# The entry of a second mixer: the norm's factor put on results, and the projection walked by chunks

## The diff under test

The sums, `kv` and `w_dq` change places and forms. VectorE writes `XNK` (gain only) right behind each addition to `X`, and `XM` (gain only) behind all of these. TensorE runs `kv` first, chunk by chunk over all four tiles, then the sums of squares, then `w_dq` in four banks that `kv` does not use, with the latent's sums ahead of its last tile. The norm's factor `RTK` is multiplied into the results when they leave the banks, by VectorE.

```diff
@@ TensorE
-            norm(2)
             for s in range(4):
                 full("kv", 0, s)
+            for k, c in enumerate(CHUNK_ORDER):
+                pe.wait_ge(xn_ready, XN_KV + k + 1)
+                if k == 0:
+                    pe.wait_ge(x_ready, 4)
+                for s in range(4):
+                    mm = pe.matmul(ps[KV_BANK[s]][:, 0:TOK], raw[s][:, c * P:(c + 1) * P], XNK[:, c, :],
+                                   start=k == 0, stop=k == DC - 1)
+                    if k == DC - 1:
+                        mm.then_inc(proj_done, 1)
+            norm(2)
+            for t in range(4):
+                full("w_dq", 0, t)
+                if t == 3:
+                    pe.wait_ge(kv_free, 1)
+                    norm(3)
                 for c in range(DC):
-                    pe.wait_ge(xn_ready, XN_KV + c + 1)
-                    mm = pe.matmul(ps[s][:, 0:TOK], raw[s][:, c * P:(c + 1) * P], XNK[:, c, :],
+                    if t == 0:
+                        pe.wait_ge(xn_ready, XN_MIX1 + c + 1)
+                    mm = pe.matmul(ps[DQ_BANK[t]][:, 0:TOK], raw[t][:, c * P:(c + 1) * P], XM[:, c, :],
                                    start=c == 0, stop=c == DC - 1)
                 mm.then_inc(proj_done, 1)
-            norm(3)
-            pe.wait_ge(kv_free, 1)
-            project("w_dq", XM, come=(xn_ready, XN_MIX1))
+            pe.wait_ge(proj_evac, EVAC["w_dq"] + 1)
             pe.wait_ge(ct_ready, 1)
@@ ScalarE
             square(2, X, lambda c: act.wait_ge(x_ready, c + 1), load_mla, order=CHUNK_ORDER)
-            for s in range(LC):
-                act.wait_ge(proj_done, PLAIN["kv"] + s + 1)
-                ins = act.activation(CR[:, s, :], ps[s][:, 0:TOK], ACT.Copy)
-                if s == LC - 1:
-                    link(ins)
-            act.wait_ge(xn_ready, XN_MIX1 + DC)
-            square(3, CR, lambda c: None)
-            evacuate("w_dq", lambda k, s: act.activation(at_chunk(CQ, k), ps[s][:, 0:TOK], ACT.Copy))
+            square(3, CR, lambda c: act.wait_ge(cr_ready, c + 1))
+            square(4, CQ, lambda c: act.wait_ge(proj_evac, EVAC["w_dq"] + c + 1))
@@ VectorE, end of the first layer
                 for k, c in enumerate(CHUNK_ORDER):
                     dve.wait_ge(y_turned, DC * l + k + 1)
                     dve.tensor_tensor(X[:, c, :], X[:, c, :], ps[CHUNK_BANK[k]][:, 0:TOK], ALU.add).then_inc(x_ready, 1)
-                dve.wait_ge(x_ready, DC * (l + 1))
+                    if k:
+                        gained(XNK, CHUNK_ORDER[k - 1], G_KV, k)
+                gained(XNK, CHUNK_ORDER[DC - 1], G_KV, DC)
@@ VectorE, second mixer
-            inv_rms(2, D)
-            scaled(XNK, X, G_KV, DC, xn_ready)
-            scaled(XM, X, G_MIX1, DC, xn_ready)
-
+            for c in range(DC):
+                dve.tensor_scalar(XM[:, c, :], X[:, c, :], gains[:, G_MIX1 + c:G_MIX1 + c + 1], None, ALU.mult)\
+                    .then_inc(xn_ready, 1)
+            inv_rms(2, D, RTK)
+
+            dve.wait_ge(proj_done, PLAIN["kv"] + 4)
+            for s in range(LC):
+                dve.tensor_tensor(CR[:, s, :], ps[KV_BANK[s]][:, 0:TOK], RTK[:], ALU.mult).then_inc(cr_ready, 1)
...
+            def latent_queries(t):
+
+                dve.wait_ge(proj_done, PLAIN["w_dq"] + t + 1)
+                dve.tensor_tensor(CQ[:, t, :], ps[DQ_BANK[t]][:, 0:TOK], RTK[:], ALU.mult).then_inc(proj_evac, 1)
+
+            for t in range(3):
+                latent_queries(t)
             inv_rms(3, LAT)
             scaled(CT, CR, G_CKV, LC).then_inc(ct_ready, 1)
-            ones_for(4)
+            latent_queries(3)
             inv_rms(4, QLORA)
@@ banks
+SUM_BANK = (7, 7, 0, 7, 7, 7)
+KV_BANK = (1, 2, 3, 7)
+DQ_BANK = (4, 5, 6, 0)
```

More of the change, by code:

```diff
@@ L149, in build @@
         RV = at("RV", HL + 2720, [P, TOK])
+        RTK = at("RTK", HL + 3008, [P, TOK])
         SQF = at("SQF", NX, [P, DC, TOK])
@@ L249, in build @@
         M4 = M3 + 6144
-        XNK = at("XNK", M4, [P, DC, TOK])
+        XNK = at("XNK", M2, [P, DC, TOK])
         KN = at("KN", M4, [P, HEADS // 2, SEQ])
@@ L309, in build @@
             "k_done", "k_evac", "vv_done", "vv_evac", "ao_ready", "ot_done"))
+        cr_ready = sem("cr_ready")
         y_fin, qs_ready, kv_free = sem("y_fin"), sem("qs_ready"), sem("kv_free")
@@ L406, in norm_chunk @@
                 if c == 0:
-                    pe.wait_ge(ones_ready, k + 1)
+                    pe.wait_ge(ones_ready, ONES_AT[k])
                 pe.wait_ge(sq_ready, N_BEFORE[k] + c + 1)
@@ L410, in norm_chunk @@
                 one, sq = (onesF, SQF) if k in FFN_NORMS else (ones, SQ)
-                mm = pe.matmul(ps[7][:, 0:TOK], one[:], sq[:, c, :], start=c == 0, stop=last)
+                mm = pe.matmul(ps[SUM_BANK[k]][:, 0:TOK], one[:], sq[:, c, :], start=c == 0, stop=last)
                 if last:
@@ L692, in _ @@
                     pe.wait_ge(k_evac, t - 1)
+                else:
+                    pe.wait_ge(proj_evac, EVAC["w_dq"] + 2 + t)
                 out = ps[5 + t % 2]
@@ L1130, in _ @@
             act.activation(CN[:], ps[4][0:NSAMP, 0:LAT], ACT.Copy).then_inc(cn_ready, 1)
-            square(4, CQ, lambda c: act.wait_ge(proj_evac, EVAC["w_dq"] + 4))
             act.wait_ge(ct_ready, 1)
@@ L1241, in ones_for, with inv_rms @@
                 dve.memset((onesF if k in FFN_NORMS else ones)[:], 1.0).then_inc(ones_ready, 1)
-            def inv_rms(k, width):
-                rt, rv = (RTF, RVF) if k in FFN_NORMS else (RT, RV)
+            def inv_rms(k, width, out=None):
+                rt, rv = (RTF, RVF) if k in FFN_NORMS else (out or RT, RV)
                 dve.wait_ge(ss_done, k + 1)
-                dve.tensor_scalar(rv[:], ps[7][:, 0:TOK], 1.0 / width, EPS, ALU.mult, ALU.add).then_inc(ms_ready, 1)
+                dve.tensor_scalar(rv[:], ps[SUM_BANK[k]][:, 0:TOK], 1.0 / width, EPS, ALU.mult, ALU.add).then_inc(ms_ready, 1)
                 dve.wait_ge(sqrt_ready, k + 1)
@@ L1542, in experts, with gained @@
                     dve.tensor_copy(YT[:, 1, half * 512:(half + 1) * 512], ps[5 + 2 * half][:]).then_inc(yt_dve, 1)
-                ones_for((2, 6)[l])
+                ones_for(2)
+                def gained(dst, c, gain, ready):
+                    dve.wait_ge(x_ready, ready)
+                    dve.tensor_scalar(dst[:, c, :], X[:, c, :], gains[:, gain + c:gain + c + 1], None, ALU.mult)\
+                        .then_inc(xn_ready, 1)
                 for k, c in enumerate(CHUNK_ORDER):
@@ L1656, in _ @@
             experts(0)
-            inv_rms(2, D)
-            scaled(XNK, X, G_KV, DC, xn_ready)
-            scaled(XM, X, G_MIX1, DC, xn_ready)
-            dve.wait_ge(mla_in, 16 * MLA_LOADS)
[L1664 to L1670, removed]
+            for c in range(DC):
+                dve.tensor_scalar(XM[:, c, :], X[:, c, :], gains[:, G_MIX1 + c:G_MIX1 + c + 1], None, ALU.mult)\
+                    .then_inc(xn_ready, 1)
+            inv_rms(2, D, RTK)
+            dve.wait_ge(proj_done, PLAIN["kv"] + 4)
+            for s in range(LC):
+                dve.tensor_tensor(CR[:, s, :], ps[KV_BANK[s]][:, 0:TOK], RTK[:], ALU.mult).then_inc(cr_ready, 1)
+            dve.wait_ge(mla_in, 16 * MLA_LOADS)
+            dve.tensor_tensor(KR[:], ps[KV_BANK[2]][:, 0:TOK], COS[:], ALU.mult)
+            link(dve.tensor_tensor(KT[:], ps[KV_BANK[3]][:, 0:TOK], SIN[:], ALU.mult))
+            dve.wait_ge(cr_ready, LC)
+            link(dve.tensor_tensor(KR[:], KR[:], KT[:], ALU.add))
+            dve.tensor_tensor(KR[:], KR[:], RTK[:], ALU.mult).then_inc(kr_ready, 1)
             dve.wait_ge(kr_ready, 1)
             dve.memset(stat[:, 0, 3, 7:8], 0.0).then_inc(kv_free, 1)
-            ones_for(3)
+            def latent_queries(t):
[3 more added lines that the diff above has]
+                latent_queries(t)
             inv_rms(3, LAT)
             scaled(CT, CR, G_CKV, LC).then_inc(ct_ready, 1)
-            ones_for(4)
+            latent_queries(3)
             inv_rms(4, QLORA)
+            dve.wait_ge(proj_evac, EVAC["w_dq"] + 4)
             scaled(CQN, CQ, G_Q, QC, xn_ready)
@@ L1876 @@
 N_CHUNKS = [8, 8, 8, LC, QC, 8, 8]
+ONES_AT = (1, 2, 3, 3, 3, 4)
+SUM_BANK = (7, 7, 0, 7, 7, 7)
+KV_BANK = (1, 2, 3, 7)
+DQ_BANK = (4, 5, 6, 0)
 N_BEFORE = [sum(N_CHUNKS[:k]) for k in range(7)]
```

## The computation

```python
def rmsnorm(x, g):
    return x * rsqrt(mean(x * x, axis=-1) + 1e-6) * g

def shared_kv(h, pos, kv_norm, w_dkv, ckv_norm, w_kr):
    hn = rmsnorm(h, kv_norm)
    c = rmsnorm(hn @ w_dkv, ckv_norm)          # 1024 -> 256
    kr = rope(hn @ w_kr, pos)                  # 1024 -> 32
    return c, kr

def mla_queries(x_n, pos, w_dq, q_norm, w_uq, w_uk):   # x_n = rmsnorm(h, ln_mix[1])
    q = rmsnorm(x_n @ w_dq, q_norm) @ w_uq     # 1024 -> 512 -> 16 heads * 96
    ...
```

## Baseline

| what | us |
|---|---|
| median of 3 runs | 2028.94 (2028.82 to 2029.34) |
| the profiled execution's own time | 2030.47 |
| its span | 2028.7 |
| TensorE busy in the span | 1981.5 (98%), mean granted clock 0.99 |
| last turn and first matmul of the sums of squares | 951.76 and 951.91, sums take 4.13 |
| first matmul of the keys behind `w_dq` (its end of stage) | 1002.58 |
| `w_uq`, first half, 64 matmuls at the full clock | 15.76 |
| granted clock, 952 to 956 / 960 to 964 / 979 to 981 / 983 to 985 | 1.00 / 0.50 / 1.00 / 0.50 |
| GB/s of the DMA engines, 964 to 970 / 970 to 976 / 976 to 980 / 983 to 985 | 400 / 395 / 406 / 35 |

### Its profile

One profiled execution on the slowest core, in us unless ns is written; L12 is line 12 of the kernel. 1 busy time (PEld: TensorE's weight loads), 2 busy tenths in 40 slices (PEclk: granted clock), 3 DMA queues, 4 the chain that ended last, 5 costly groups with the idle time before them and its releaser, 6 DMA issues.

```text
span 2028.7 us, 38831 instructions
## 1 busy us (share of the span) xinstructions
PE 1981.5 (98%) x11872; PEld 1721.5 (85%) x11872; DVE 1465.9 (72%) x3413; ACT 995.5 (49%) x2066; POOL 893.4 (44%) x743
## 2 busy tenths in 40 slices
PE   7999999999999999998998999999999999999998
PEld 5799999999998888887665599999999998888886
DVE  5545995888878877886205245995888878877887
ACT  2445557444455555554114245557444455555554
POOL 1056998766662212220000056998777662211220
PEclk9999999999999999999989999999999999999999
DMA  4354555444459988886826054555444458888884
GB/s 165 128 177 145 180 184 183 148 144 139 142 190 315 312 289 272 297 290 211 305 86 208 30 171 143 186 181 181 147 143 145 145 183 304 308 302 268 293 295 149
DMA packets 118468, 410.00 MB, mean 202 GB/s; under 512 B 14786, under 2 KB 15970, under 8 KB 117634
## 3 DMA queue, kind: packets, MB, share of 16 engines
q1 hardware_dynamic: 95664, 333.75, 47.1%
q0 software_dynamic: 18432, 67.12, 11.2%
q10 hardware_dynamic: 4306, 8.34, 1.2%
HBM read 407.37 MB, written 1.66 MB: 202 GB/s over the span
## 4 chain that ended last, share of the span: by engine, by line
PE 60%; issue 24%; POOL 15%; POOLq 0%; ACT 0%; DVE 0%; ACTq 0%; DVEq 0%
PE ps L578 32%; POOL lo L1812 14%; PE ps L539 12%; PE ps L541 6%; PE ps L552 6%; PE ps L466 1%; PE ps L467 1%; PE ps L468 1%; POOLq L1811 0%; POOL SQ L1788 0%; ACT rows L1061 0%; POOLq L1816 0%; DVE XT L1518 0%; PE ps L609 0%; ACT hi L916 0%
## 5 line engine op out<-in xcount | busy, mean ns | idle before, releaser
L1812 POOL TENSOR_TENSOR lo<-raw,hi 128x512 fp32r<-128x512 f32 x576 | 741.2, 1290 | 461.3 <-ACT hi L916 422.5
L916 ACT ACTIVATE hi<-raw 128x512 fp32r<-128x512 f32 x1088 | 654.5, 624 | 438.9 <-PE ps L541 243.6
L578 PE MATMUL ps<-hi,WH 128*128 128x512 f32 x1024 | 398.7, 389 | 0.0
L578 PE MATMUL ps<-lo,WH 128*128 128x512 f32 x1024 | 398.4, 389 | 0.0
L578 PE MATMUL ps<-hi,WL 128*128 128x512 f32 x1024 | 398.4, 389 | 0.0
L539 PE MATMUL ps<-XHL,hi 128*128 128x512 f32 x1056 | 383.3, 402 | 0.0
L1474 DVE TENSOR_TENSOR lo<-raw,hi 128x512 fp32r<-128x512 f32 x512 | 332.1, 688 | 0.7 <-ACT hi L916 0.7
L541 PE MATMUL ps<-XHL,lo 128*128 128x256 f32 x1056 | 295.9, 280 | 0.0
L467 PE MATMUL ps<-XHL,hi 128*128 128x256 f32 x992 | 281.5, 284 | 0.0
L468 PE MATMUL ps<-XHL,lo 128*128 128x256 f32 x992 | 279.7, 282 | 0.0
L466 PE MATMUL ps<-XHL,hi 128*128 128x256 f32 x992 | 278.1, 280 | 0.7 <-POOL lo L1812 0.7
(11 more groups left out here) (297 smaller groups left out, 2800.0 us busy)
## 6 DMA issues: line engine op xcount, KB each, us to landing
raw<-in_stream SPq DMA_DIRECT2D x592, 512.0 KB, 3.3
pg<-in_pool SPq DMA_DIRECT2D x64, 320.0 KB, 5.2
SK<-in_sk ACTq DMA_DIRECT2D x2, 1024.0 KB, 8.2
X<-in_x SPq DMA_DIRECT2D x4, 288.0 KB, 4.2
wg<-in_wg ACTq DMA_DIRECT2D x1, 1024.0 KB, 8.4
rows<-in_u_rows,SE POOLq DMA_INDIRECT x64, 5.4
rows<-in_v_rows,SE POOLq DMA_INDIRECT x64, 5.4
wukn<-in_wukn ACTq DMA_DIRECT2D x1, 1024.0 KB, 5.6
```

What stands on the lines that cost most here:

```text
L578: mm = pe.matmul(ps[4 + 2 * half + nb][:], w[s % 2][:, t], x[k % 4][:], start=first and n == 0, stop=last and n == 2, skip_group_check=True)
L916: act.activation(hi[k % 4][:], raw[s][:, half * HALF:(half + 1) * HALF], ACT.Copy)\
L1812: pool.tensor_tensor(lo[k % 4][:], raw[k // 2][:, half], hi[k % 4][:].bitcast(F32), ALU.subtract)\
```

## Forecast, written ahead of the run

The prediction took the landing of w_dq's first weights, behind the pages, as the limit: 983.4 + 17.4 + 1.0 + 2.5 = 1004.3 for the keys, 1.7 us later, the rest unchanged; forecast 2030.3 us, 8 in 10 between 2026.6 and 2032.6.

## Timing with the edit

New time over old: 1.0014, so close to no change.

Over 20 runs of each, the changed kernel took 2030.73 us (median, 2026.93 to 2032.20) and the kernel before 2027.66 us (2026.06 to 2029.38). The ratio is 1.0014, with a 95% interval of 1.0008 to 1.0021: slower by 2.8 us, between 1.6 and 4.3. The profiled execution of the changed kernel took 2028.91 us, with a span of 2027.1 us. It is one of its shorter runs, so the two spans must not be subtracted; the stage has to be read in the traces.

A forecast was written before the change was run, and what follows sets the result against it.

The forecast's parts named there:

- kv at once and at full clock: Before kv: the 5.67 us of idle time go; kv starts at about 952.3 and lasts some 15.5 us instead of 17.37.
- The first tile's landing: Before w_dq: its first weights, issued behind 16 page loads, land 9.2 us after issue, at about 983.4.
- The delay by the multiplications: Additions to X: seven multiplications of 0.37 us move page table, pages and weights back by up to 2.6 us.
- w_dq at half clock "at its start as now": At w_dq: it takes 17.4 us from the first tile's landing, with half clock at its start as before.
- The sum: Up to the keys: 983.4 + 17.4 + 1.0 + 2.5 = 1004.3 against 1002.58, 1.7 us later.
- What follows: Behind the start of the keys: everything keeps its order and length.
- within 0.2%: Whole kernel: time within 0.2% of the kernel before, chance 0.80; faster by over 0.2% 0.12, slower by over 0.2% 0.08.

The follow-up runs named there:

- a second comparison: The changed kernel, 11 runs, unaltered, beside 21 runs of the kernel before on one chip: ratio 1.0010 (1.0001 to 1.0020), mean spans 2028.23 and 2025.99 us.

## Looking back

### Why the prediction was right, and where a term missed

Times "from the first turn" are counted from TensorE's first matmul of the stage, the stage ends where the keys' first matmul starts, and a tile is one 512 KB load of weights.

**The main cause.** The change lets TensorE run kv and the sums without a gap, and then w_dq has no weights. In the changed kernel TensorE waited 10.56 us for w_dq's first tile, which stood behind 16 page loads at 400 GB/s. With the weights of w_dq (and those of the next projection, w_uq) issued ahead of the pages and nothing else altered, that wait was gone, the keys started 13.0 us earlier, and the ratio to the kernel before went from 1.0014 to 0.9943. The same reordering in the kernel before gave 0.9996 (0.9985 to 1.0006). So the gain exists, and it was lost to the order of the loads. That the time came out not equal but 2.8 us longer goes with a longer path, which the traces show: the additions that release the page table were spread by 1.5 us, and pages, weights and w_dq moved with it. With the multiplications put behind the additions, w_dq started 1.50 us earlier than in one profile of the changed kernel and 2.44 earlier than in the other. An estimate of the path at full clock, which is the time from the first turn to the end less half of TensorE's busy time at half clock, was then only 0.3 us longer than before (1066.3 us against 1066.0), instead of 2.2 and 3.1.

**kv at once and at full clock: right.** Forecast were a start at 952.3 and 15.5 us; measured 952.60 and 15.77, with the sums done at 972.24 where 972 was forecast.

**The first tile's landing: right in mechanism.** The forecast took 9.2 us from issue to landing from the old trace (the median of the first two tiles; the first alone took 8.8), added the later issue and came to 983.4, or 34.7 us behind the first turn. The two profiles of the changed kernel gave 33.36 and 34.30, with 9.1 and 9.9 us from the first tile's issue to its landing. The Trainium skill says on the page "DMA: Bandwidth & Descriptors", section "Issuing engines are not separate DMA queues", that transfers run on the same 16 DMA engines whichever engine issues them. The traces agree: from 958 to 965 in the kernel before, ScalarE's constants took 88.8% of the DMA engines' time and SyncE's pages 11.0%. Behind constants and pages the four tiles took 9.9 us (median), ahead of the pages 4.1.

**The delay by the multiplications: right in sign, mis-sized.** Forecast were seven times 0.37 = 2.6 us; measured 1.48. Six stand ahead of the last addition, not seven, and each adds 0.24 us, not its duration of 0.36, as instructions of VectorE in a row overlap (an addition of 0.44 and a multiplication of 0.36 together take 0.645). With the multiplications put behind the additions, the table was issued 1.49 us earlier.

**w_dq at half clock "at its start as now": right in kind, mis-sized.** Before, the idle time ahead of w_dq was 1.87 us, and all of w_dq took 17.37 us, of which 1.7 were lost to the clock (it took 15.68 at full clock with the loads reordered). Now the idle time is 10.56 us, the clock is at 0.50 before w_dq starts and full near 987, and the first three tiles take 14.11 us (14.64 in a second profile) instead of the 11.80 that they need at full clock: 2.3 to 2.8 us lost. In return kv loses nothing, where it lost 1.6 (17.37 against 15.77). Over the whole stage the changed kernel lost 2.3 and 2.8 us, the kernel before 3.3.

**The sum.** Forecast were a first tile at 34.7, 18.4 for w_dq with the latent's sums inside, and 2.5 to the keys, 1.7 us more than before for the stage. Measured were 33.36, 18.97 and 2.36, or 34.30, 19.48 and 2.37: 0.86 and 2.32 us more. The delay was 1.1 us smaller than forecast, the tile's time to landing differs by 0.8 us between the two profiles, and the loss to the clock was larger by 0.6 and 1.1. The errors have opposite signs and partly cancel. What follows was forecast to keep its length, and did: 51.92 us before and 52.01 after from the keys to the attention's first scores. The measured 2.8 us (1.6 to 4.3) were called within 0.2%, and are. That 2030.3 us came so near to the measured 2030.73 is in part luck. It builds on 2028.94, the median of three runs of the kernel before, whose median over twenty is 2027.66, so the forecast holds a change of 1.4 us (its own sum gives 1.7), and 2.8 was measured.

Whether the longer path makes all of the 2.8 us stays open. At full clock it is an estimated 2.2 and 3.1 us, 2.0 and 2.9 of them in this stage, and in a second comparison the mean spans differed by 2.2 us; but the loss to half clock was 13.9 us in the profile before and 9.5 and 10.4 in those of the changed kernel, and in the other runs it isn't known. In the kernel before, half clock at the attention's entry reached from 1054 to 1064, in the changed kernel from about 1056 to 1059, which made that profile of the changed kernel come out 1.6 us shorter in span although its keys started later.

### What to carry to other kernels

Before work is moved forward on an engine, follow what it will need next: here the operands of the following stage were issued by another engine, behind pages that are first read some 80 us later (at 1056 against 973), and nothing of the change touched that order. A transfer that is just in time in the old schedule becomes the limit in the new one, so its issue order belongs to the same change. And an instruction put between two others can delay something far away (here a small table, issued behind the last square), which the trace shows only if the chain is followed from the transfer back to its first issue.

### What the runs showed of the hardware that was not expected

- The same program differs by 6.8 us between runs on one chip (spans 2022.2 to 2029.0), and this goes with the mean granted clock (0.994 to 0.990). Behind the same 1.87 us of idle time, w_dq took 17.37 us in the kernel before and 15.68 in the same kernel with its loads reordered; in two profiles of the changed kernel w_dq's first three tiles took 14.11 and 14.64 us. The Trainium skill's page "TensorE: Matmul & The Clock Gate", section "What's actually happening", says that the point at which the clock changes varies from run to run of one kernel; the two profiles of the changed kernel agree: the clock was full again 4.5 us behind w_dq's start in one and 5.5 in the other.
- Twenty matmuls whose result nobody reads, put into a wait, made the kernel faster: mean span 2025.30 us against 2028.23, mean granted clock 0.9941 against 0.9905, 11 runs each.
- Span times mean granted clock is not the time that a kernel would take at full clock. The product came out alike (2009.10 and 2008.87 us) for two kernels whose paths, counted in the traces, differ by 2 to 3 us by the estimate above. One reason is that the clock is also at 0.50 while TensorE waits: for 5.7 and 8.1 us of the stage in the changed kernel, for 3.6 before.
- A multiplication of 0.36 us between two additions of 0.44 us moved the next addition back by only 0.24 us.
